# First attention: ScalarE instead of VectorE scales the outputs by the denominators

## The diff under test

The item `ao` leaves VectorE. In its place ScalarE reads the bank in four instructions, one per head (128x64 each), each with its head's reciprocal as the per-partition scale, where VectorE had two 128x128 multiplications with a broadcast operand. ScalarE waits on `att_max` for the reciprocals, whose last signal is now given by the last chunk's reciprocal; VectorE waits, ahead of writing `aden`, until the chunk before has been read.

```diff
@@ ScalarE
                     step.frees(af(apT[:, 2:4], b[:].rearrange("p (i s n) -> p i s n", i=2, s=2), ACT.Copy), (it, 1))
+                elif kind == "ao":
+                    act.wait_ge(N["att_max"], min(j + 2, NT + 1))
+                    b = side_product(act, (it, 0))
+                    for h in range(4):
+                        x = slice(128 * (h % 2) + 64 * (h // 2), 128 * (h % 2) + 64 * (h // 2) + 64)
+                        ins = af(atts[:, j, x], b[:, x], ACT.Identity, scale=aden[:, h:h + 1])
+                        if h < 3:
+                            step(ins)
+                        else:
+                            step.frees(ins, (it, 0))
@@ VectorE
                 elif kind == "ap":
                     dve.wait_ge(N["att_exp"], j + 1)
+                    if j > 0:
+                        side_consumed(dve, (("ao", j - 1), 0))
                     step(v.tensor_tensor(aden[:], asum[:], ads[:], ALU.add))
-                    step(v.reciprocal(aden[:], aden[:]))
-                elif kind == "ao":
-                    b = side_product(dve, (it, 0))
-                    for p in range(2):
-                        o = atts[:, j, :].rearrange("p (k q d) -> p q k d", k=2, q=2)[:, p]
-                        s = b[:, 0:256].rearrange("p (k q d) -> p q k d", k=2, q=2)[:, p]
-                        ins = v.tensor_tensor(o, s, widen(aden[:, 2 * p:2 * p + 2], 64), ALU.mult)
-                        if p == 0:
-                            step(ins)
-                        else:
-                            step.frees(ins, (it, 0))
+                    step(v.reciprocal(aden[:], aden[:]), "att_max" if j == NT - 1 else None)
```

## The program it belongs to

```python
    s = jnp.where(valid[None, :, None, None, None, :], s, -jnp.inf)
    sink = jnp.broadcast_to(sinks..., s.shape[:-1] + (1,))
    p = jax.nn.softmax(jnp.concatenate([s, sink], axis=-1), axis=-1)[..., :band]
    o = jnp.einsum('bckgij,bcjkd->bcikgd', p.astype(v.dtype), vb)
    return o.reshape(bsz, t, ATT_DIM)
...
        att = swa_sink_alibi(a_q, a_k, a_v, attn_sinks[l])
        ssd = ssd_mixer(...)
        gdn = gdn_mixer(...)
        mix = jnp.concatenate([att, ssd, gdn], axis=-1) @ w_out[l]
```

## Where the time went without the edit

| | |
|---|---|
| median of 3 runs | 2187.75 us (2187.08 to 2193.18) |
| the profiled execution's own time | 2194.68 us |
| span of the profile | 2192.5 us |
| busy: TensorE, VectorE, ScalarE, GpSimd | 2087.4, 1290.8, 954.7, 991.6 us |
| mean granted TensorE clock | 0.979 |

### Its profile

One profiled execution on the slowest core, in us unless ns is written; L12 is line 12 of the kernel. 1 busy time (PEld: TensorE's weight loads), 2 busy tenths in 40 slices (PEclk: granted clock), 3 DMA queues, 4 the chain that ended last, 5 costly groups with the idle time before them and its releaser, 6 DMA issues. The chain is left out here.

```text
span 2192.5 us, 30040 instructions
## 1 busy us (share of the span) xinstructions
PE 2087.4 (95%) x10677; PEld 1761.1 (80%) x10685; DVE 1290.8 (59%) x1872; ACT 954.7 (44%) x1693; POOL 991.6 (45%) x723
## 2 busy tenths in 40 slices
PE   7999999889998999999999988989999999999997
PEld 7888877778786788888888867779998888887886
DVE  3443604867447743434379797789998865225532
ACT  4332215556224434343345654248884445443011
POOL 2333434533345688888840312210003469884344
PEclk9999998989999999999999999999999999999999
DMA  5233412353622122222244424210001111333331
GB/s 164 73 99 113 142 56 49 66 127 54 159 58 87 29 58 68 77 68 77 68 155 148 149 78 143 98 30 1 1 1 34 39 39 47 109 96 106 106 125 77
DMA packets 185892, 179.49 MB, mean 82 GB/s; under 512 B 27556, under 2 KB 147088, under 8 KB 184336
## 3 DMA queue, kind: packets, MB, share of 16 engines
q1 hardware_dynamic: 157568, 107.51, 16.8%
q10 hardware_dynamic: 19216, 46.99, 5.8%
q0 software_dynamic: 8960, 23.07, 4.8%
HBM read 150.81 MB, written 49.81 MB: 91 GB/s over the span
## 5 line engine op out<-in xcount | busy, mean ns | idle before, releaser
L1223 POOL TENSOR_SCALAR w_hi<-w_raw 128x1024 fp32r<-128x1024 f32 x67 | 76.3, 1139 | 470.1 <-issue 313.2
L1365 PE MATMUL gemm<-h_hi,w_hi 128*128 128x512 f32 x688 | 272.7, 396 | 4.6 <-POOL h_lo L1277 4.6
L1367 PE MATMUL gemm<-h_hi,w_lo 128*128 128x512 f32 x688 | 269.2, 391 | 0.0
L1366 PE MATMUL gemm<-h_lo,w_hi 128*128 128x512 f32 x688 | 268.9, 391 | 0.0
L969 POOL TENSOR_TENSOR w_lo<-wsum,w_hi 128x512 fp32r<-128x512 f32 x160 | 214.1, 1338 | 100.9 <-ACT w_hi L1842 92.9
L1842 ACT ACTIVATE w_hi<-wsum 128x512 fp32r<-128x512 f32 x171 | 108.2, 633 | 182.0 <-POOL wsum L960 93.6
L969 POOL TENSOR_TENSOR w_lo<-w_raw,w_hi 128x512 fp32r<-128x512 f32 x86 | 117.8, 1370 | 138.0 <-ACT w_hi L1842 133.6
L1226 POOL TENSOR_TENSOR w_lo<-w_raw,w_hi 128x1024 fp32r<-128x1024 f32 x67 | 166.3, 2482 | 5.6
L1447 PE MATMUL gemm<-h_hi,w_hi 128*128 128x512 f32 x416 | 161.9, 389 | 0.0
L1448 PE MATMUL gemm<-h_lo,w_hi 128*128 128x512 f32 x416 | 161.8, 389 | 0.0
L1449 PE MATMUL gemm<-h_hi,w_lo 128*128 128x512 f32 x416 | 161.8, 389 | 0.0
(11 more groups left out here) (494 smaller groups left out, 5382.2 us busy)
## 6 DMA issues: line engine op xcount, KB each, us to landing
w_raw<-in_w_in SPq DMA_DIRECT2D x60, 512.0 KB, 3.9
down_sums<-in_ffn_w_down POOLq DMA_DIRECT2D x24, 768.0 KB, 7.3
w_raw<-in_ffn_w_gate SPq DMA_DIRECT2D x22, 512.0 KB, 3.9
w_raw<-in_ffn_w_up SPq DMA_DIRECT2D x22, 512.0 KB, 4.0
w_raw<-down_sums SPq DMA_DIRECT2D x44, 256.0 KB, 2.7
w_raw<-in_ffn_w_down SPq DMA_DIRECT2D x44, 256.0 KB, 2.8
w_raw<-in_w_out SPq DMA_DIRECT2D x16, 512.0 KB, 3.8
sig_spill<-quad ACTq DMA_DIRECT2D x5, 1024.0 KB, 3.9
```

Of the source, the lines that this page charges most:

```text
L1223: gp.tensor_scalar(hi[:], raw[key % 4][:], 1.0, 0.0, ALU.mult, ALU.add).then_inc(pool_hi, 1)
L1365: mm(o, hi[:, k, m], act[0][:, k, t], start=k == 0, stop=False)
L1366: mm(o, hi[:, k, m], act[1][:, k, t], start=False, stop=False)
L1367: last = mm(o, lo[:, k, m], act[0][:, k, t], start=False, stop=k == kt - 1)
```

## A guess before measuring

ScalarE and GpSimd holding each other once per chunk was taken as the bound. Six chunks (+7.8 us) and the seventh (+1.3 us), less perhaps 0.5 us from VectorE's relief, gave +8.6 us and 2196.4 us, range 2191.5 to 2201.

## On the chip

Change in run time: +0.47%.

Six runs of the changed kernel have a median of 2202.68 us (2197.21 to 2203.7). Six runs of the kernel before, the three quoted above among them, have 2192.58 us (2187.08 to 2193.57): the three later ones all lay above 2192. The ratio is 1.0047, 95% interval 1.0031 to 1.0064, that is slower by 10.3 us with an interval of 6.8 to 14.0 us. (The ratios in this text are estimated over all runs of both kernels and differ a little from the quotient of the medians, which are 10.1 us apart here.) The lowest and the highest runs of the two kernels are 10.1 us apart as well, and their ranges don't overlap. Beside the executions of the experiments, on another occasion, the changed kernel took 2200.1 us against 2190.28 us: ratio 1.0043, interval 1.0028 to 1.0058.

What follows compares the result with a forecast made beforehand.

Steps and rivals of the forecast that it cites:

- a ring that turns once per chunk: Attention interleaved with the SSD mixer: ScalarE and GpSimd hold each other, waiting 48.0 and 39.7 us in eight chunks.
- The size of one activation: Each added 128x64 ScalarE activation out of PSUM: about 314 ns by extrapolation, about 1.3 us for four with issue gaps.
- Six chunks, +7.8 us from the added instructions: ScalarE's added activations, between the `asb` and `E` exponentials, push the next `E` in six chunks: +7.8 us.
- The seventh, +1.3 us: In the seventh chunk the added activations push the first unpacking of the inverse, which starts the next stage: +1.3 us.
- TensorE's later start does no harm: The side buffer is freed later, but TensorE's work up to `ed` should still fit; no time added.
- Relief of VectorE, -0.5 us: The change takes 0.62 us per chunk from VectorE, off the ring; less crowding there gives back perhaps 0.5 us.
- The sum: Whole kernel: +8.6 us, passed on whole since later stages wait for this one; slower given a chance of 0.75.
- the first term of the sum: Time of the kernel before, to which +8.6 us was added: 2187.75 us, the median of three runs.

## Looking back

### Why the prediction was right in its mechanism and missed its range

**The main cause.** The kernel became slower because four activations, 1.38 us per chunk with their gaps, were put into the one part of ScalarE's program that GpSimd waits for (squares of `mixs`, exponentials `asb` and `E`, then `ed`), while GpSimd's work on `xs`, which starts when `ed` is written, makes ScalarE wait in turn before the next squares: a ring that turns once per chunk. Six chunks, from the squares of chunk 0 to those of chunk 6, grew from 84.60 to 92.43 us; ScalarE's part of them grew by 8.27 us, six times 1.38, and GpSimd's part didn't grow (40.73 and 40.29 us). Four such activations alone, added to the kernel before within that part (two instructions earlier than in the change) with VectorE still doing the scaling, made it slower by a ratio of 1.0046 (1.0031 to 1.0061), as much as the change did (1.0043 and 1.0047), and lengthened six chunks to 93.02 us. The same four activations behind the write of `ed` left six chunks at 84.61 us and the whole at a ratio of 0.9992 (0.9981 to 1.0003).

**The size of one activation.** Extrapolated from wider ones to 314 ns, measured 314 ns. Four of them with their gaps were put at 1.3 us and took 1.38 us.

**Six chunks, +7.8 us from the added instructions.** Near: they added 8.27 us to ScalarE's part. That the chunks grew by 92.43 - 84.60 = 7.83 us in all, the very number, is partly luck, since 0.44 us came back in GpSimd's part.

**The seventh, +1.3 us.** Right: the unpacking of the inverse, which opens the GDN recurrence, began 1.53 us later after the squares than before, 1.39 us of it the added instructions. Over the recurrence that follows, nothing can be read from single traces: from the first unpacking to the last load of `uw` it is 86.3 us before, 85.65 after, 87.1 in a second trace of the changed kernel, and 83.4 to 86.5 in those of the other kernels, whose recurrence is the same.

**TensorE's later start does no harm.** The prediction said that TensorE's work would still fit although the PSUM bank with the attention's output is freed later. As far as the traces show, right for this kernel. TensorE waited 15.0 us in six chunks for the bank, and in the chunk at 431 us of the changed kernel's trace its products for `yd` (an output of the SSD mixer) took 3.68 us where they took 1.90:

```profile
431.51 3.68 PE L1651 MATMUL side<-xc,E 128*128 128x64 f32 x16 [2.33 <-ACT atts L2050]
```

Two windows of the same trace (us, then busy us of TensorE, its weight loads, VectorE, ScalarE, GpSimd, then granted clock, DMA share, GB/s):

```profile
429.00:431.50 2.50, 0.18 (x2) 0.00 (x0) 2.33 (x6) 2.27 (x10) 0.00 (x0) 0.93 0.01 3
431.50:435.00 3.50, 3.49 (x17) 3.50 (x18) 1.73 (x5) 3.14 (x9) 0.00 (x0) 0.50 0.00 0
```

The granted clock of 431.5 to 435 us was 0.50, the lower of its two levels, 1.2 GHz, after TensorE had been busy for 0.18 us of the 2.5 before. That there are two levels and nothing between is also what the Trainium skill says in "TensorE: Matmul & The Clock Gate", section "What's actually happening". Even so the delay only ate into ScalarE's idle time: `apT`, the copy that ScalarE makes behind `ed`, came 1.22 us late in that chunk, and the wait for GpSimd after it fell from about 5.5 to 4.08 us. With the activations added and the bank freed as before, the chunks took as long. But the prediction put this term at nothing without a margin: with ScalarE's work as before and VectorE scaling late, so that the bank was free 5.9 us after the squares on average, six chunks took 2.6 us more, because ScalarE waited 2.7 us more for VectorE's `ads`; at 4.1 us they took no more than before. The change has 5.2 us, between the two; a hold of that length without the activations was not measured.

**Relief of VectorE, -0.5 us.** The changed kernel's six chunks are 0.6 us shorter than with the activations added and VectorE unrelieved, and its waits for VectorE's `ads` are 0.98 us there against 1.76. The size fits, but it is one trace against one. Against the kernel before, these waits hardly moved (1.10 us); the 0.44 us that came back lie in GpSimd's part, which is as short (40.29 us) with VectorE unrelieved, so they aren't this relief.

**The sum.** +8.6 us was forecast; +10.3 us was measured (6.8 to 14.0). The forecast lies within the interval, and the traces have 7.83 + 1.53 = 9.4 us of it ahead of the recurrence.

**The step that failed** is the first term of the sum, the time of the kernel before, to which the +8.6 us was added, and with it the width of the range. The prediction took 2187.75 us, the median of three runs, though the third of them was 2193.18 us and the profiled execution 2194.68. With six runs the kernel before stands at 2192.58 us, 4.8 us higher. 2192.58 + 8.6 = 2201.2 would have been 1.5 us from the measured 2202.68; as it was, 2196.4 was 6.3 us low and the upper end of 2201 was passed by 1.7 us. Where such a median falls is partly luck: on the other occasion the kernel before had nine runs from 2185.78 to 2187.79 us, ten from 2190.28 to 2192.95, and none between, and the changed kernel took 2200.1 us, inside the range of 2191.5 to 2201.

**What stays open.** The kernel in which VectorE frees the bank late (after 5.9 us on average) lost 9.6 us by its medians (ratio 1.0044, and 1.0053 a second time), but its six chunks only 2.6 us, in both traces. Where the rest went wasn't shown; its runs above 2197 us had lower granted clocks (0.975 to 0.979) than the kernel before beside it (0.979 to 0.988). Its lowest run was 5.8 us above the lowest of the kernel before and its highest 11.1 us above the highest. The change looks otherwise: lowest, median and highest all lie 10.1 us above those of before. A part of its loss could still have that nature, up to the 0.9 us that the traces leave over and the width of the interval.

### What to carry to other kernels

When two engines wait for each other once per turn, an engine that is 44% busy can still be fully on the path: mark which of its instructions lie between the wait that it ends and the signal that it gives, and put new work only outside that part, right after the signal. Before adding a difference to a base, look at the spread of the base's runs; if it is as large as the effect, the range has to hold it.

### What the runs showed of the hardware

The time of a run goes with its mean granted TensorE clock, even for one kernel on one core: of 19 runs of the kernel before, the nine with a clock of 0.984 to 0.988 took 2185.78 to 2187.79 us and the ten with 0.979 to 0.982 took 2190.28 to 2192.95 us, a spread of about two thirds of what the change costs. Of 13 further runs three lay between (2188.16 us at 0.986, 2189.15 at 0.982, 2189.9 at 0.981), so it isn't two clean levels. Which of the two, clock or time, brings about the other isn't shown. And a PSUM bank held longer cost either nothing or a lot: free 4.1 us after the squares on average, the kernel was as fast as before (0.9991); free after 5.9 us it was 9.6 us slower by the medians. These are two points, and only 2.6 us of the 9.6 are explained.
